# Turning an expert's hidden rows on TensorE, with gate and up columns in other places

## The diff under test

The columns of gate and up are laid out anew, so that the products of one group of tokens stand on its own 32 partitions over 768 columns, and the last 256 columns of all three groups stand on partitions 96 to 127. The number and size of the matmuls of gate/up is the same. SiLU and the multiplication become three instructions each. VectorE's turning is taken out. In its place TensorE turns the product with six transposes of 128 x 128 (`hidden`) into parts of banks 5, 6 and 7 of PSUM, after down of the expert before, and ScalarE copies them into `hdT` with five instructions (`hidden_in`). TensorE now waits for `hd_rdy` ahead of turning the gathered rows, since both use banks 6 and 7. The order of w_down's rows changes to fit.

```diff
@@ TensorE
-                pe.wait_ge(gathered.sem, (l * (EXP + 1) + e) * 16 + 16)
+                n = l * (EXP + 1) + e
+                pe.wait_ge(gathered.sem, n * 16 + 16)
...
-                    for g in range(3):
+                    for c in range(3):
                         for q in range(4):
-                            last = mm(PS[GRP * q:GRP * (q + 1), g * 512:(g + 1) * 512], xe[:, k, GRP * g:GRP * (g + 1)],
-                                      w[:, q, :], start=(k == 0), stop=(k == KD - 1), skip_group_check=True)
+                            grp, col_ = (q, c) if q < 3 else (c, 3)
+                            last = mm(PS[GRP * q:GRP * (q + 1), c * 512:(c + 1) * 512], xe[:, k, GRP * grp:GRP * (grp + 1)],
+                                      w[:, col_, :], start=(k == 0), stop=(k == KD - 1), skip_group_check=True)
...
+            def hidden(E):
+
+                pe.wait_ge(hm_rdy.sem, 3 * E + 3)
+                for j in range(6):
+                    o = 2560 + j * P if j < 4 else (6 + j - 4) * 512 + 384
+                    last = nc.tensor.transpose(PS[:, o:o + P], hid[:, j * P:(j + 1) * P], ident[:, :])
+                last.then_inc(ht_ps.sem, 1)
...
                 tokens_in(l, 1)
+                pe.wait_ge(xe_rdy.sem, xe_rdy.at(l, 2))
+                hidden(l * EXP)
                 with pe.Fori(1, EXP) as e:
                     E = l * EXP + e
-                    pe.wait_ge(hm_rdy.sem, E)
                     gate_up(l, e, E)
+                    pe.wait_ge(hd_rdy.sem, E)
                     tokens_in(l, e + 1)
                     down(E - 1)
-                pe.wait_ge(hm_rdy.sem, hm_rdy.at(l, EXP))
+                    pe.wait_ge(xe_rdy.sem, l * (EXP + 1) + (e + 2))
+                    hidden(E)
@@ ScalarE
             def silu_gate(E):
                 act.wait_ge(gu_used.sem, 4 * E + 4)
-                if not isinstance(E, int) or E:
-                    act.wait_ge(hd_rdy.sem, E)
-                A(hid, PS[:, 0:1536].rearrange("p (g c) -> p g c", g=3)[:, :, 0:REST], ACT.Silu).then_inc(sg_rdy.sem, 1)
+                A(hid[0:PAD, 0:512], PS[0:PAD, 0:512], ACT.Silu).then_inc(sg_rdy.sem, 1)
+                A(hid[0:PAD, 512:MAIN], PS[0:PAD, 1024:1024 + REST], ACT.Silu).then_inc(sg_rdy.sem, 1)
+                A(hid[PAD:P, :].rearrange("p (g c) -> p g c", g=3),
+                  PS[PAD:P, 0:1536].rearrange("p (g c) -> p g c", g=3)[:, :, 0:REST], ACT.Silu).then_inc(sg_rdy.sem, 1)
+
+            def hidden_in(E):
+
+                act.wait_ge(ht_ps.sem, E + 1)
+                low = bank(5).rearrange("p (j s) -> p j s", j=4)
+                high = PS[:, 3072:4096].rearrange("p (j s) -> p j s", j=2)[:, :, 384:512]
+                A(hdT[:, 0:4, :], low[:, :, 0:PAD], ACT.Copy)
+                A(hdT[:, 4:6, :], high[:, :, 0:PAD], ACT.Copy)
+                for g in range(2):
+                    A(hdT[:, 6:8, GRP * g:GRP * (g + 1)], low[:, 2 * g:2 * g + 2, PAD:P], ACT.Copy)
+                A(hdT[:, 6:8, 2 * GRP:PAD], high[:, :, PAD:P], ACT.Copy).then_inc(hd_rdy.sem, 1)
@@ VectorE
             def times_up(E):
-                dve.wait_ge(sg_rdy.sem, E + 1)
-                V.tensor_tensor(hid, hid, PS[:, 0:1536].rearrange("p (g c) -> p g c", g=3)[:, :, REST:512], ALU.mult).then_inc(hm_rdy.sem, 1)
-
-            def hidden_turned(E):
-
-                dve.wait_ge(hm_rdy.sem, E + 1)
-                dve.wait_ge(dn_used.sem, 2 * E + 1)
-                V.transpose(hdT[:, :, :].rearrange("p b (g s) -> p g b s", g=3),
-                            hid.rearrange("p g (b r) -> p g b r", r=GRP)).then_inc(hd_rdy.sem, 1)
+                rest = PS[PAD:P, 0:1536].rearrange("p (g c) -> p g c", g=3)[:, :, REST:512]
+                hrest = hid[PAD:P, :].rearrange("p (g c) -> p g c", g=3)
+                for i, (h_, up) in enumerate(((hid[0:PAD, 0:512], PS[0:PAD, 512:1024]),
+                                              (hid[0:PAD, 512:MAIN], PS[0:PAD, 1024 + REST:1536]), (hrest, rest))):
+                    dve.wait_ge(sg_rdy.sem, 3 * E + (i + 1))
+                    V.tensor_tensor(h_, h_, up, ALU.mult).then_inc(hm_rdy.sem, 1)
...
                     tokens_in(loop, l, e + 1)
                     column(loop, l, e + 2, 1, idx_g[:, :], idx_rdy)
-                    hidden_turned(E)
                     rows_out(l, e - 1, E - 1)
@@ layout of the weights in DRAM
-    d = w_down.reshape(n, 4, KD, GRP, D).transpose(0, 2, 1, 3, 4).reshape(n, 2, 4, P, D).transpose(0, 1, 3, 2, 4).reshape(n, 2, P, 4096)
-    gu = np.concatenate([w[..., q * REST:(q + 1) * REST] for q in range(4) for w in (g, u)], axis=-1)
+    d = w_down.reshape(n, 2, 4, P, D).transpose(0, 1, 3, 2, 4).reshape(n, 2, P, 4096)
+    gu = np.concatenate([g[..., 0:512], u[..., 0:512], g[..., 512:MAIN], u[..., 512:MAIN], g[..., MAIN:], u[..., MAIN:]], axis=-1)
```

More of the change, by code:

```diff
@@ L177, in build @@
         ys = RA[0:SLOT, D:2 * D]
-        hid = RA[:, 2 * D:2 * D + MAIN].rearrange("p (g c) -> p g c", g=3)
+        hid = RA[:, 2 * D:2 * D + MAIN]
         g2r = RA[0:SLOT, 3 * D:4 * D]
@@ L358, in build @@
         dn_used = Signal("dn_used", 2 * EXP, primed=True)
-        sg_rdy = Signal("sg_rdy", EXP)
-        hm_rdy = Signal("hm_rdy", EXP)
+        sg_rdy = Signal("sg_rdy", 3 * EXP)
+        hm_rdy = Signal("hm_rdy", 3 * EXP)
+        ht_ps = Signal("ht_ps", EXP)
         hd_rdy = Signal("hd_rdy", EXP)
@@ L1352, in _ @@
                 silu_gate(l * EXP)
+                hidden_in(l * EXP)
                 with act.Fori(1, EXP) as e:
-                    silu_gate(l * EXP + e)
+                    E = l * EXP + e
+                    silu_gate(E)
+                    hidden_in(E)
         @block.vector
@@ L1405, in column, with tokens_in @@
                     ins.then_inc(sig.sem, 1)
-            def scaled(ch, place):
+            def tokens_in(ch, l, e):
+                n = l * (EXP + 1) + e
+                dve.wait_ge(xT_ps.sem, n + 1)
                 for i, (m, op) in enumerate(((amp2[:, :, :], ALU.mult), (mod[:, 24:32, :], ALU.add))):
@@ L1411, in scaled @@
                         v = m[:, :, st:st + 1].rearrange("p (b j) s -> p b j s", b=2).broadcast_to([P, 2, 4, w])
-                        rows = place[:, :, :, a:a + w]
+                        rows = xT_view[:, :, :, a:a + w]
                         out = xe[:, :, a:a + w].rearrange("p (b j) s -> p b j s", b=2) if i else rows
@@ L1417, in scaled @@
                 ins.then_inc(xe_rdy.sem, 1)
-            def tokens_in(ch, l, e):
-                dve.wait_ge(xT_ps.sem, l * (EXP + 1) + e + 1)
-                scaled(ch, xT_view)
             def times_up(E):
-                dve.wait_ge(sg_rdy.sem, E + 1)
-                V.tensor_tensor(hid, hid, PS[:, 0:1536].rearrange("p (g c) -> p g c", g=3)[:, :, REST:512], ALU.mult).then_inc(hm_rdy.sem, 1)
-            def hidden_turned(E):
-                dve.wait_ge(hm_rdy.sem, E + 1)
-                dve.wait_ge(dn_used.sem, 2 * E + 1)
-                V.transpose(hdT[:, :, :].rearrange("p b (g s) -> p g b s", g=3),
-                            hid.rearrange("p g (b r) -> p g b r", r=GRP)).then_inc(hd_rdy.sem, 1)
+                rest = PS[PAD:P, 0:1536].rearrange("p (g c) -> p g c", g=3)[:, :, REST:512]
[4 more added lines that the diff above has]
+                    V.tensor_tensor(h_, h_, up, ALU.mult).then_inc(hm_rdy.sem, 1)
             def rows_out(l, e, E):
@@ L1872, in _ @@
                 column(first, l, 2, 1, idx_g[:, :], idx_rdy)
-                hidden_turned(l * EXP)
                 first.end()
```

## The program it belongs to

```python
def expert_choice_ffn(h, w_router, w_gate, w_up, w_down):
    ...
    gates, idx = lax.top_k(aff.T, cap)
    xe = xs[idx]
    hid = jax.nn.silu(jnp.einsum('ecd,edf->ecf', xe, w_gate)) * jnp.einsum('ecd,edf->ecf', xe, w_up)
    ye = jnp.einsum('ecf,efd->ecd', hid, w_down) * gates[..., None].astype(h.dtype)
    out = jnp.zeros_like(xs).at[idx.reshape(-1)].add(ye.reshape(-1, D))
```

## Where the time went without the edit

| | before |
|---|---|
| time, median of 3 | 1936.06 us (1936.0 to 1936.73) |
| the profiled execution: its own time, its span | 1936.73 us, 1934.9 us |
| PE busy | 1802.2 us (93%) |
| DVE busy | 645.4 us (33%) |
| ACT busy | 316.3 us (16%) |
| mean granted TensorE clock | 0.971 |

### One profiled run, no edit

One profiled execution on the slowest core, in us unless ns is written; L12 is line 12 of the kernel. 1 busy time (PEld: TensorE's weight loads), 2 busy tenths in 40 slices (PEclk: granted clock), 3 DMA queues, 4 the chain that ended last, 5 costly groups with the idle time before them and its releaser, 6 DMA issues. The chain is left out here.

```text
span 1934.9 us, 34017 instructions
## 1 busy us (share of the span) xinstructions
PE 1802.2 (93%) x14758; PEld 903.8 (47%) x14758; DVE 645.4 (33%) x1362; ACT 316.3 (16%) x680; POOL 200.3 (10%) x275
## 2 busy tenths in 40 slices
PE   4999989958999999999699999899599999999995
PEld 2455655432445454544254666454224444444443
DVE  2345885251212121212143458843412121212121
ACT  2224643120000000000022245421100000000000
POOL 1004300000000000001010142000001010000000
PEclk9999999978999999999889999999799999999998
DMA  9750022237999999999995300232389999999995
GB/s 385 294 228 1 1 107 97 99 137 263 385 396 401 404 403 405 401 405 399 410 354 213 131 1 7 100 131 87 123 318 392 404 398 407 394 409 392 410 394 195
DMA packets 56201, 526.51 MB, mean 272 GB/s; under 512 B 12046, under 2 KB 13694, under 8 KB 26142
## 3 DMA queue, kind: packets, MB, share of 16 engines
q1 hardware_dynamic: 49134, 501.44, 64.1%
q0 software_dynamic: 6336, 21.63, 4.6%
q10 hardware_dynamic: 672, 2.62, 0.3%
HBM read 503.91 MB, written 24.38 MB: 273 GB/s over the span
## 5 line engine op out<-in xcount | busy, mean ns | idle before, releaser
L623 PE MATMUL PS<-arena,xe 128*32 128x512 f32 x6144 | 678.6, 600 | 12.0 <-DVE xe L1414 9.9
L623 PEld LDWEIGHTS PS<-arena,xe 128*32 128x32 f32 x6144 | 249.2, 111 | 420.4 <-issue 403.6
L639 PE MATMUL PS<-arena,hdT 128*32 128x512 f32 x1536 | 267.9, 598 | 19.0 <-DMA arena<-w_exp 15.1
L641 PE MATMUL PS<-arena,hdT 128*32 128x256 f32 x1024 | 265.7, 382 | 0.0
L1426 DVE TENSOR_TENSOR RA<-RA,PS 128x768 f32<-128x768 f32 x32 | 30.5, 953 | 595.2 <-ACT RA L1136 595.2
L1136 ACT ACTIVATE RA<-PS 128x768 f32<-128x768 f32 x32 | 25.9, 810 | 1004.6 <-PE PS L623 1004.6
L683 PE MATMUL PS<-arena,RB 128*128 128x512 f32 (+1 forms) x480 | 183.4, 530 | 0.0
L644 PE MATMUL PS<-arena,hdT 128*32 128x256 f32 x1536 | 156.8, 381 | 0.0
L645 PE MATMUL PS<-arena,hdT 128*32 128x256 f32 x512 | 153.2, 381 | 0.0
L1025 PE MATMUL PS<-arena,RB 128*128 128x512 f32 x320 | 138.9, 593 | 0.0
L641 PEld LDWEIGHTS PS<-arena,hdT 128*32 128x32 f32 x1024 | 110.6, 110 | 27.5 <-issue 0.8
(11 more groups left out here) (286 smaller groups left out, 1674.6 us busy)
## 6 DMA issues: line engine op xcount, KB each, us to landing
arena<-w_exp SPq DMA_DIRECT2D x192, 2048.0 KB, 18.1
arena<-ada_rest SPq DMA_DIRECT2D x16, 2048.0 KB, 7.9
ada<-ada_first SPq DMA_DIRECT2D x8, 2048.0 KB, 28.6
arena<-w_in SPq DMA_DIRECT2D x4, 2048.0 KB, 10.8
arena<-w_out SPq DMA_DIRECT2D x2, 4096.0 KB, 13.4
arena<-w_in SPq DMA_DIRECT2D x4, 1536.0 KB, 29.1
RC<-x_res SPq DMA_DIRECT2D x2, 2560.0 KB, 11.2
x_res<-RC SPq DMA_DIRECT2D x10, 512.0 KB, 2.6
```

Source lines behind the costliest of these rows:

```text
L623: last = mm(PS[GRP * q:GRP * (q + 1), g * 512:(g + 1) * 512], xe[:, k, GRP * g:GRP * (g + 1)], w[:, q, :], start=(k == 0), stop=(k == KD - ...
L639: mm(PS[GRP * q:GRP * (q + 1), 1536:2048], tok(q), w[:, 0:512], start=first, **flags)
L641: mm(PS[96:P, 1536 + grp * REST:1536 + (grp + 1) * REST], tok(grp), w[:, MAIN:D], start=first and grp == 0, **flags)
```

## A guess before measuring

The prediction took TensorE to set the pace where the change acts. Its terms, 29 + 2 - 1 - 7, made the kernel about 22 us slower, 1958 us, with a range of 1947 to 1968 us.

## On the chip

Run time went up by 0.65%.

| | before | after |
|---|---|---|
| time, median of 4 | 1936.03 us | 1946.68 us (1944.28 to 1948.24) |
| ratio, 95% interval | | 1.0065 (1.0047 to 1.0084) |
| the profiled execution: its own time, its span | 1936.73 us, 1934.9 us | 1947.06 us, 1945.3 us |
| PE busy | 1802.2 us | 1828.2 us |
| DVE busy | 645.4 us | 650.7 us |

The change made the kernel 10.65 us slower by the medians (0.55%). The ratio of the runs taken together is 1.0065, which is 12.6 us, and its interval is 9 to 16 us; three further executions of the changed kernel took 1947.06, 1950.35 and 1952.67 us. The timeline of the changed kernel shows both switches of the loop, each in one expert (L625 is gate/up, L613 the turning of gathered rows, L635 the new transposes, L649 down; columns are start us, length us).

What follows compares the result with a forecast made beforehand.

Steps and rivals of the forecast that it cites:

- TensorE sets the pace, so work taken from VectorE gives nothing back: In the expert loop, VectorE's turning of 0.98 us was hidden behind TensorE, so removing it gains nothing.
- Six transposes and the switch of tiles add 0.9 us for each of 32 experts: On TensorE's path, transposes of about 0.65 us plus a net switch of 0.2 to 0.3 us: 29 us in all.
- Each layer's start costs 1 us more, beside its transposes: At each layer's first expert nothing hides the longer SiLU chain: 1 us each, 2 us.
- The last down waits a microsecond less: At the last down of layer 1, the wait shortens by a microsecond: 1 us off the sum.
- Late weights absorb 7 us: Late in each layer TensorE waits for lagging weights; a slower TensorE gives them time, absorbing some 7 us over both layers.
- The rival that the DMA engines are the true limit: In the loop, busy DMA engines absorb all that TensorE adds, leaving 1936 us; chance of ending within 0.2%: 0.05.

## Looking back

### Why the prediction was right in direction and too high in size

The kernel took 1946.68 us, 10.65 us more than before; 1958 us, 22 us more, was forecast, with 1947 us as the lower end of the range. The time lies 0.3 us under that end, and the slowdown is a little under half of the forecast.

- *TensorE sets the pace, so work taken from VectorE gives nothing back.* Right. With VectorE's turning put back in the changed kernel, the period of an expert was 31.80 us, as before, and the time 1936.70 us (ratio 1.0007, interval 0.9994 to 1.0020). That run has the new layout and the three-piece SiLU and multiplication, so these cost nothing either.
- *Six transposes and the switch of tiles add 0.9 us for each of 32 experts.* Right in mechanism and in size: the period went from 31.80 to 32.745 us, 0.945 us more. The kernel before with six unused transposes for every expert had the same period of 32.75 us, so TensorE's own time for the transposes and their switch is the whole of it.
- *Each layer's start costs 1 us more, beside its transposes.* This term was too high. The distance from the first expert's SiLU to the second's holds both, and it grew by 1.22 and 0.52 us, 1.7 us together, where the sum has 3.8 us (0.9 and 1 us for each layer). The longer chain of SiLU and multiplications did lengthen TensorE's pause after the first expert by 0.9 us, from 3.04 to 3.96 us, but what follows went faster. After either pause the granted clock is 0.50, the lower of its two levels (1.2 GHz of 2.4), and it came back 5.6 and 5.8 us after work began again in the kernel before and 4.7 and 3.6 us after in the changed one. How long it stays low is partly luck: in another run of the new layout, without the modulation weights, the two distances were 27.88 and 28.61 us instead of 28.54 and 27.91 us, so that some 0.7 us of each says nothing.
- *The last down waits a microsecond less.* The wait for VectorE ahead of it fell from 3.9 to 1.9 us, but a wait of 2.1 us for weights followed where there had been 0.7 us, and the transposes stand there too; from the last SiLU to the end the changed kernel took 0.28 us more.
- *Late weights absorb 7 us.* This is the step that failed. What came back was 18.3 us: 15.13 us net between the last SiLU of layer 0 and the first of layer 1, and 1.5 and 1.7 us in the last periods of the layers. The price without it was 28.7 us, or 29.7 us with the one set of transposes that stands in that stretch, against 30 us forecast. That these two agree is partly luck, as the transposes cost 1.2 us more than forecast (32 x 0.945 us against 29 us) and the layer starts some 2 us less.

The prediction read waits in two stretches, the middle of layer 0 and the end of layer 1, and took their small numbers for both layers. The end of layer 0 has its own: the last down waited 14.5 us for its weights. The page before has it in a group's idle column, of which the greater part is this one wait:

```profile
L639 PE MATMUL PS<-arena,hdT 128*32 128x512 f32 x1536 | 267.9, 598 | 19.0 <-DMA arena<-w_exp 15.1
```

The main cause of the measured outcome is therefore a sum of two things, and each was tried by itself. TensorE's transposes add 0.945 us an expert, 28.7 us in all with the layer starts. Most of what came back was idle time at the end of layer 0, where TensorE waited for weights that lay behind 8 MB of modulation weights for layer 1, in a queue already late. With those 8 MB left out of both kernels, the kernel before took 1921.08 us and the changed one 1943.97 us: the same change then costs 22.9 us instead of 10.65 us (21.5 instead of 12.6 us by the ratios). The backlog is needed as well: the changed kernel fetches the same 8 MB, but its 2 MB parts, asked for between 800 and 900 us, landed after 12.5 us where those of the kernel before took 24.5 us, and its last down waited 2.2 us at first and 1.1 us once more. About 1.8 us of the time won in that stretch seems to be clock and not waiting: in the kernel before, the 14.5 us of waiting left the granted clock at 0.66 over the 9 us that followed, where the changed kernel has 1.00, and from the start of that down to the next layer's first SiLU it took 453.7 us against 451.9 us. That this difference is the clock's is argued from the rows and was not tried by itself.

The rival that the DMA engines are the true limit and would absorb everything was given 1936 us. It was half right, and the trace says how. In the kernel before, the time from issue to landing of a 2 MB part rose from 13.4 to 24.5 us between 500 and 900 us, and the last periods of layer 1 were 32.55 and 32.75 us though TensorE could do 31.80 us. So the weights come at about 32.7 to 33 us an expert (an estimate from these periods and those of layer 0, 31.96 and 33.10 us), and TensorE ran ahead of them on what had been loaded before the layer's experts began. That lead lasts for 13 experts of 16, and for so long a slower TensorE shows in full. By the Trainium skill's page "DMA: Bandwidth & Descriptors", section "Bandwidth", 16 MB from HBM moved at 425 GB/s. The trace is a little below it in the mean, 403 GB/s from 600 to 700 us with a DMA share of 1.01, and above it in the slices with 433 GB/s.

What is left open is small. The kernel before with six unused transposes for every expert took 1939.36 us, 7 us under the changed kernel, and the first distances between experts, 24.5 us against 28.5 and 27.9 us, make up 7.4 us. In that kernel the transposes fall into the pause after the first expert, and the clock stays at 1.00. With six transposes in that pause alone the kernel before took 1931.38 us (ratio 0.9978, interval 0.9966 to 0.9991). The same aid failed in the changed kernel, 1947.24 us, where 2.11 us of the pause had gone by before the transposes could begin, against 1.23 us. That this is the reason is argued and not shown, and whether something that fills the pause from its start would work there was not tried.

### What to carry to other kernels

Before pricing an addition to a pipelined loop from its steady middle, follow the time from issue to landing of the transfers over the whole loop and look at the waits of its last round and of every outer stage: a rising latency with no wait says that the pacing engine lives on a lead. The wait comes later, and here it came in one lump of 14.5 us where 8 MB more were asked for in the same queue. An added microsecond a round is paid in full while the lead lasts, and from there on only as far as the rounds become longer than the transfers allow. What an engine off the path did for nothing is dear on the engine that sets the pace: VectorE's hidden 0.98 us became 0.945 us of TensorE for each expert.

### What the runs showed of the hardware

- Six transposes of 128 x 128 between matmuls on 32-column tiles cost 0.945 us of TensorE's time, though the weight loads of all six span only 0.64 us. The other 0.3 us is the switch, and the weight loads stand idle for 0.41 us ahead of the six and 0.17 us behind them; some idle time was there without them too.
- After a pause of 3.0 us, with the transposes of the gathered rows just ahead of it, the granted clock fell to 0.50 and came back 5.6 us after work began again; gate/up then took 23.58 us instead of 20.81 us. Split by six transposes into 1.23 and 0.94 us, the same pause left it at 1.00; a pause split into 2.11 and 0.31 us, and one into 2.11 and 0.98 us, did not keep it there (0.50, and 0.58 over the next 3 us). This agrees with the Trainium skill's page "TensorE: Matmul & The Clock Gate", Part 1, by which the lower clock is the default and activity releases it.
- Idle transposes whose results nobody reads made a kernel 3.7 us faster (1935.06 to 1931.38 us) by standing in a pause: the gate/up behind it took 20.81 us instead of 23.58 us.
